# Third products of the gather in pairs on the upper and lower half of TensorE's rows

## What was changed

The sample tile is written twice: high and low part on rows 0 to 63 as before, and again on rows 64 to 127, with the ranks copied to all four groups of 32 rows; the memset of the lower half goes. The gather takes two blocks of features at a time, which go to two different banks of PSUM. The first four matmuls of both blocks run as before; then the third product of one block is made on rows 0 to 63 and that of the other on rows 64 to 127. ScalarE is told of two banks together, after all four of their blocks.

```diff
--- before.py
+++ after.py
@@ -817,21 +817,26 @@
 
                     pe.wait_ge(oh_ready, n + 1)
                     pe.wait_ge(c_added, FREE + added * KC)
-                    for j in js:
-                        for k in (2 * j, 2 * j + 1):
-                            o = ps[:, SWAP[j], k % 2 * 256:k % 2 * 256 + 256]
-                            x = slice(k * P, k * P + P)
-                            if k == 0:
-                                pe.wait_ge(xh_ready, (L + 1) * NT)
-                                pe.wait_ge(xl_ready, (L + 1) * NT)
-                            if k == 4:
-                                pe.wait_ge(sh_hid, (L + 1) * ME)
-                            for t in range(NT - 1):
-                                mm(o, xh[:, t, x], oh[:, t, :], start=t == 0, stop=False)
-                                mm(o, xl[:, t, x], oh[:, t, :], start=False, stop=False)
-
-                            last = mm(o, xh[:, NT - 1, x], oh[:, NT - 1, :], start=False, stop=True)
-                        last.then_inc(xg_full, 1)
+                    place = lambda k: ps[:, SWAP[k // 2], k % 2 * 256:k % 2 * 256 + 256]
+                    for j in js[::2]:
+                        for i in range(2):
+                            pair = (2 * j + i, 2 * j + 2 + i)
+                            for k in pair:
+                                x = slice(k * P, k * P + P)
+                                if k == 0:
+                                    pe.wait_ge(xh_ready, (L + 1) * NT)
+                                    pe.wait_ge(xl_ready, (L + 1) * NT)
+                                if k == 4:
+                                    pe.wait_ge(sh_hid, (L + 1) * ME)
+                                for t in range(NT - 1):
+                                    mm(place(k), xh[:, t, x], oh[:, t, :], start=t == 0, stop=False)
+                                    mm(place(k), xl[:, t, x], oh[:, t, :], start=False, stop=False)
+
+                            for g, k in enumerate(pair):
+                                r = slice(g * 2 * TS, (g + 1) * 2 * TS)
+                                last = mm(place(k), xh[r, NT - 1, k * P:k * P + P], oh[r, NT - 1, :], start=False, stop=True)
+                                if i == 1:
+                                    last.then_inc(xg_full, 1)
 
                 def up(n, u):
 
@@ -1137,8 +1142,10 @@
                 norm_back(L, V_G1, V_B1, Z_FILL1)
                 def keep_high(t):
                     n = TOK[t][1]
-                    activation(xh[0:n, t, :].rearrange("p (k f) -> p f k", k=KC),
-                               tok[0:n, t, :].rearrange("p (f k) -> p f k", k=KC), ACT.Copy).then_inc(xh_ready, 1)
+                    for at in (0,) if t < NT - 1 else (0, 2 * TS):
+                        last = activation(xh[at:at + n, t, :].rearrange("p (k f) -> p f k", k=KC),
+                                          tok[0:n, t, :].rearrange("p (f k) -> p f k", k=KC), ACT.Copy)
+                    last.then_inc(xh_ready, 1)
 
                 act.wait_ge(tok_act, (2 * L + 1) * NT)
                 act.wait_ge(tok_dve, 2 * L + 1)
@@ -1523,17 +1530,16 @@
                 stats(L, 0, 4.0 * LN_EPS)
                 dve.wait_ge(kv_stored, (L + 1) * 64)
                 V.memset(score[:, 2, :], 0.0).then_inc(score_clear, 1)
-                V.memset(xh[2 * TS:P, NT - 1, :].bitcast(F32), 0.0)
                 norm_back(L, V_G1, V_B1, Z_FILL1)
 
                 def keep_low(t):
                     n = TOK[t][1]
                     dve.wait_ge(xh_ready, L * NT + t + 1)
-                    low = xl[:, t, :] if t < NT - 1 else xh[TS:2 * TS, t, :]
-                    V.tensor_tensor(low.rearrange("p (k f) -> p f k", k=KC),
-                                    tok[0:n, t, :].rearrange("p (f k) -> p f k", k=KC),
-                                    xh[0:n, t, :].bitcast(F32).rearrange("p (k f) -> p f k", k=KC), ALU.subtract)\
-                        .then_inc(xl_ready, 1)
+                    for low in (xl[:, t, :],) if t < NT - 1 else (xh[TS:2 * TS, t, :], xh[3 * TS:4 * TS, t, :]):
+                        last = V.tensor_tensor(low.rearrange("p (k f) -> p f k", k=KC),
+                                               tok[0:n, t, :].rearrange("p (f k) -> p f k", k=KC),
+                                               xh[0:n, t, :].bitcast(F32).rearrange("p (k f) -> p f k", k=KC), ALU.subtract)
+                    last.then_inc(xl_ready, 1)
 
                 keep_low(0)
                 dve.wait_ge(logits_T, L + 1)
@@ -1587,7 +1593,9 @@
                 link(V.scalar_tensor_tensor(rank[:, :, :], ps[:, 3, 0:NT * NE].rearrange("p (t e) -> p t e", t=NT), 1.0,
                                             sel[:, :, :], ALU.add, ALU.mult))
                 link(V.tensor_scalar(rank[:, :, :], rank[:, :, :], -1.0, None, ALU.add))
-                link(V.tensor_copy(rank[TS:2 * TS, NT - 1, :], rank[0:TS, NT - 1, :]))
+                for g in range(1, P // TS):
+                    last = V.tensor_copy(rank[g * TS:g * TS + TS, NT - 1, :], rank[0:TS, NT - 1, :])
+                link(last)
 
 
                 def one_hot(n, i):
```

## The computation

```python
eidx, gate = _route(x2, w_router, e_bias)
shared = (jax.nn.silu(x2 @ ws1) * (x2 @ ws3)) @ ws2
ff = shared + _moe_routed(x2, eidx, gate, w1, w3, w2)
x = _layernorm(DN_ALPHA * x + ff.reshape(B, T, D), ln2_g, ln2_b)

def run_block(args):
    tok, e = args
    xb = xpad[tok]
    hdn = jax.nn.silu(xb @ w1[e]) * (xb @ w3[e])
    return hdn @ w2[e]
```

## The kernel as it stood

| what | before |
|---|---|
| time, median of 3 (us) | 1648.08 (1647.92 to 1648.87) |
| the profiled execution: its time, its span (us) | 1647.49, 1645.7 |
| TensorE matmul busy | 97% of the span |
| VectorE, ScalarE busy | 45%, 35% |
| chain that ended last: TensorE, VectorE | 92%, 5% |
| of it the gather's lines L830, L831, L833 | 4%, 4%, 2% |
| L833, third products | 256 matmuls, mean 283 ns |
| L563, dense products of 128 rows | 736 matmuls, mean 303 ns |
| granted TensorE clock, mean | 0.997 |

### One profiled run, no edit

How to read it: one execution, slowest core, us unless ns; L and a number is a source line. 1 busy time by engine, 2 the same in 40 slices (tenths; PEclk the granted TensorE clock), 3 DMA queues, 4 the chain that set the end, 5 groups by cost and what they waited for, 6 DMA issues and landing times.

```text
span 1645.7 us, 25664 instructions
## 1 busy us (share of the span) xinstructions
PE 1600.5 (97%) x9528; PEld 1052.7 (64%) x9528; DVE 744.8 (45%) x1524; ACT 577.8 (35%) x1138; POOL 23.0 (1%) x38
## 2 busy tenths in 40 slices
PE   7999999999999999999999999999999999999996
PEld 6968997555554555555588789965545555455553
DVE  5568656333323423333464786562333332342335
ACT  4756434132232222223257564342223223222222
POOL 2000000000000000000010000000000000000000
PEclk9999999999999999999999999999999999999999
DMA  7553346399999999999435534456999999999980
GB/s 204 192 194 103 127 156 236 146 372 403 403 399 394 398 406 402 394 406 392 152 116 184 179 103 145 144 205 275 387 410 392 397 411 386 415 385 408 396 354 30
DMA packets 141556, 477.35 MB, mean 290 GB/s; under 512 B 10020, under 2 KB 74084, under 8 KB 108724
## 3 DMA queue, kind: packets, MB, share of 16 engines
q1 hardware_dynamic: 139728, 473.50, 74.6%
q0 software_dynamic: 1408, 2.85, 0.6%
q10 hardware_dynamic: 356, 0.13, 0.0%
HBM read 474.88 MB, written 1.57 MB: 290 GB/s over the span
## 4 chain that ended last, share of the span: by engine, by line
PE 92%; DVE 5%; issue 1%; ACT 1%; DMA 0%; SPq 0%; DVEq 0%; ACTq 0%
PE ps L845 27%; PE ps L865 14%; PE ps L563 6%; PE ps L550 6%; PE ps L565 6%; PE ps L564 6%; PE ps L886 5%; PE ps L887 4%; PE ps L830 4%; PE ps L831 4%; PE ps L833 2%; PE ps L577 1%; PE ps L874 1%; DVE stats_of L1320 1%; PE ps L810 1%
## 5 line engine op out<-in xcount | busy, mean ns | idle before, releaser
L845 PE MATMUL ps<-experts,xg 128*64 128x512 f32 x2048 | 450.5, 592 | 2.8 <-ACT xg L1164 2.8
L845 PEld LDWEIGHTS ps<-experts,xg 128*64 128x64 f32 x2048 | 148.4, 137 | 293.0 <-issue 293.0
L865 PE MATMUL ps<-experts,hidT 128*64 128x512 f32 x1024 | 233.9, 599 | 1.8 <-ACT hidT L1178 1.8
L563 PE MATMUL ps<-parts 128*128 128x288 f32 x736 | 222.7, 303 | 0.3
L565 PE MATMUL ps<-parts,dense_lo 128*128 128x288 f32 x736 | 216.7, 294 | 0.0
L1614 DVE TENSOR_TENSOR hid<-ps,hid 128x256 f32<-128x256 f32 x64 | 27.2, 425 | 388.4 <-ACT hid L1172 388.4
L1186 ACT ACTIVATE yh<-ps,gsl 128x512 fp32r<-128x512 f32 x128 | 87.9, 687 | 228.2 <-PE ps L865 228.2
L1172 ACT ACTIVATE hid<-ps 128x256 f32<-128x256 f32 x64 | 24.6, 385 | 400.5 <-PE ps L845 400.5
L1164 ACT ACTIVATE xg<-ps,gperm_all 128x256 f32<-128x256 f32 x256 | 130.6, 560 | 63.3 <-PE ps L833 59.7
L1626 DVE SCALAR_TENSOR_TENSOR yl<-ps,gsl,yh 128x512 fp32r<-128x512 f32 x128 | 96.1, 751 | 124.4 <-ACT yh L1186 124.4
L886 PE MATMUL ps<-ohT,yh 128*128 128x288 f32 x512 | 145.1, 309 | 3.1 <-DVE yl L1626 3.1
(11 more groups left out here) (272 smaller groups left out, 2039.2 us busy)
## 6 DMA issues: line engine op xcount, KB each, us to landing
experts<-in_w SPq DMA_DIRECT2D x384, 1024.0 KB, 9.6
dense<-in_w_in SPq DMA_DIRECT2D x34, 1024.0 KB, 5.4
dense<-in_w_br_rnn SPq DMA_DIRECT2D x8, 1024.0 KB, 5.6
dense<-in_w_br_attn SPq DMA_DIRECT2D x8, 1024.0 KB, 5.2
dense<-in_w_out SPq DMA_DIRECT2D x8, 1024.0 KB, 5.2
dense<-in_ws SPq DMA_DIRECT2D x6, 1024.0 KB, 5.5
tok<-in_x_prompt SPq DMA_DIRECT2D x1, 1024.0 KB, 5.3
out_y_prompt<-tok SPq DMA_DIRECT2D x2, 512.0 KB, 2.6
```

The source lines that it names most:

```text
L563: mm(bank[:, 0:T], w_hi[:, k, col:col + P], hi[:, k, :], start=k == 0, stop=False)
L845: last = mm(ps[e % 2 * CAP:(e % 2 + 1) * CAP, 2, :], xg[:, k, e * CAP:e * CAP + CAP], experts[:, e, 0:2, k * DE:k * DE + DE], start=k == 0 ...
L865: last = mm(ps[e % 2 * CAP:(e % 2 + 1) * CAP, 3 + b, :], hidT[:, m, e % 2 * CAP:(e % 2 + 1) * CAP], experts[:, e, 2, m * D + b * 512:m * D ...
```

## Expected

The prediction took TensorE to bound the kernel where the change acts; 1648 us before, plus 29 for the passages net of the pairs' saving and 2 for ScalarE's delay, was put at about 1678 us, range 1656 to 1690.

## Timing with the edit

Run time went up by 2.0%.

The changed kernel takes 1682.76 us (median of 4, 1680.8 to 1684.07) against 1648.08 us before: 34.7 us more, a ratio of 1.0205 with a 95% interval of 1.0194 to 1.0217. The profiled execution has a span of 1680.5 us against 1645.7.

What follows compares the result with a forecast made beforehand.

Steps and rivals of the forecast that it cites:

- TensorE bounds the kernel in the gather: Where the change acts: TensorE busy 97% of the span, 92% of the chain through it, gather matmuls 120 ns apart.
- two products of 64 rows on different halves run side by side: In the gather's third products: a pair takes 120 ns instead of 240, so 128 pairs give back 15 us.
- each passage costs 150 to 200 ns each way: TensorE between 128-row and 64-row products: 300 to 400 less 120 gained, 180 to 280 ns a pair, 23 to 36 us.
- the scores products of the attention: Two 64-row products in the trace before, starting 10 ns apart; about 190 ns lost on the way in, 200 out.
- weight loads are not fetched ahead over a passage: TensorE at a change of height: weight loads seem not to be prefetched over it; no separate size given.
- The forecast for the other side (1635 us): Passages cost nothing, one-pass products' weights being loaded ahead: 15 us fall away less 2, giving 1635 us; chance of faster 0.13.
- ScalarE's later signal: ScalarE gets feature blocks two pairs at a time, delaying each layer's first up-product by about 1 us, 2 us in sum.
- VectorE's second low part and its further copies of ranks are free: The second low part and two more rank copies fit in while TensorE still does the shared expert's products.
- ScalarE has slack inside the loop: Inside the loop ScalarE has slack; listed among the smaller terms, with no size given.

## Looking back

### Why the prediction was right

The main cause of the measured 34.7 us: TensorE loses 0.33 to 0.38 us each time it goes from matmuls of 128 rows to matmuls of 64 rows and back, and the change makes it do so 128 times on the path that sets the end. Net of what the pairs save, that is 31 us. With nothing changed but the height of the third products, 256 passages in the kernel before, it took 1744.68 us instead of 1648.95, which is 0.37 us a passage. With the new order of the gather, two blocks at a time and ScalarE told after four, but full height, it took 1651.37 us.

- That TensorE bounds the kernel in the gather: right. Its busy time grew by 33.3 us, and the kernel by 34.7.
- That two products of 64 rows on different halves run side by side and give back 0.12 us a pair, 15 us in all: right. With both of them on the same half the changed kernel took 1698.52 us, 14.9 us more when each is taken against the kernel before measured beside it.
- That each passage costs 150 to 200 ns each way, read from the scores products of the attention, so 23 to 36 us net, 29 in the middle: right. From quad to quad the kernel after takes 0.96 us more for its four pairs, 0.24 us each or 31 us for 128. The scores products had shown 190 ns in and 200 out; between two blocks of the gather it is the same, 0.38 us there and back, and 0.33 where the passage leads into transposes.
- That weight loads are not fetched ahead over a passage: the trace after shows it. The load of the first matmul behind a passage starts with that matmul and not 0.12 us ahead. This holds for the gather's type with one record a matmul as for the scores' type with two. The forecast for the other side (1635 us) had the condition that such loads are made ahead, and it fell. The Trainium skill (TensorEngine Tiling (Array Packing), Key Properties) states that changing the tiling mode drains TensorE, while using another tile of the same mode does not. This case agrees: a change of height costs 0.33 to 0.38 us there and back, the upper and the lower half within one height start together. That the array is emptied first fits the late loads, but no run here separates the emptying from the load that is no longer hidden.
- That ScalarE's later signal delays the first up-projection of each layer by about 1 us: right as to the wait, which grew from 2.8 to 4.6 us over the two layers. What the prediction did not have is the clock. After the wait of 2.31 us in the first layer TensorE was granted 1.2 GHz, and the up-projection took 8.48 us where it had taken 7.09: 1.4 us that no term stood for. The new order alone cost 2.4 us.
- That VectorE's second low part and its further copies of ranks are free: right. In the trace after, the one-hot matrix of the first layer is done at 294.36 us and TensorE comes to the gather at 295.38; in the second layer it is 1124.52 and 1125.52.
- That ScalarE has slack inside the loop: right. The waits of the up-projection for it are two, one in each layer.

The terms of the sum, 1648, 29 and 2, add up to 1679 us, not to the 1678 that was put down. Against 1682.76 measured, 1679 is nearly 4 us short: 2 us are the passages (31 for 29), 1.4 us the clock, and the rest, under 1 us, lies outside the gathers and has no cause shown. The range from 1656 to 1690 is wider than the terms, which give 1673 to 1686.

### What to carry to other kernels

Before making short matmuls run side by side, count how often TensorE changes between tile heights: here a passage there and back costs 0.33 to 0.38 us and a pair saves 0.12. By these numbers some three to four pairs must stand between two passages before anything is gained; that is an estimate, as no kernel here had more than two. With one pair it lost 35 us and with two 12 us. A matmul over rows of zeros can be the cheap one: at full height its step was 0.12 us, and a further product of 64 rows on the same half made its passage longer by 0.12 us as well. So a smaller height alone gained nothing and cost the passage. Such a price shows in the distances of starts and in a weight load that starts with its own matmul, not in busy shares, which stayed at 97%.

### What the runs showed that was not expected

A passage came out at 0.37 us when 256 were added to the kernel before, but at 0.33 us when 64 of the change's 128 were taken away. The price depends on what stands behind it: 0.38 us before the next block of the gather, 0.33 us before transposes of 128 columns. Of the 256 added 194 were of the first kind; of the 64 taken away 60 were of the second.

A change of width seems to have a price too. The kernel before goes from up-projection matmuls of 128 rows and 64 columns to combine matmuls of 128 rows and 128 columns:

```profile
1314.01 0.19 PEld L886 LDWEIGHTS ps<-ohT,yh 128*128 128x128 f32 x1 [0.81 <-issue]
1314.01 0.40 PE L886 MATMUL ps<-ohT,yh 128*128 128x288 f32 x1
...
1314.25 0.29 PE L887 MATMUL ps<-ohT,yl 128*128 128x288 f32 x1
```

The load starts with its matmul, the first matmul lasts 0.40 us where the line's mean is 0.31, and the next one comes 0.24 us later where the step behind it is 0.13. It is the picture of a change of height. No run here takes it away, so its price in this kernel is not measured.

Whether the longer wait brings the lower clock is not shown either. Of the six first up-projections that waited 2.2 to 2.3 us, in the changed kernel, in the new order alone and with both products on one half, four ran into it. With the height alone one did so after a wait of 1.40 us, and none did in the kernel before or with the pairs put next to each other two by two, where the waits were 1.40 to 1.83 us.
